# Small matmuls of the chunk loop placed between the large ones of the projection unit

### Which function is being tuned?

```
o1, o2 = GLA_K_WIDTH, 2 * GLA_K_WIDTH                 # 256, 512
q, k, v, log_a = ...                                   # from rmsnorm(x) @ w_in
# within a chunk
scores  = where(mask, einsum('nbhid,nbhjd->nbhij', q_t, k_t), 0.0)
o_intra = einsum('nbhij,nbhje->nbhie', scores, vb)
# from chunk to chunk
o     = einsum('bhid,bhde->bhie', q_c, state)
state = exp(dec)[..., 0, :, None] * state + einsum('bhjd,bhje->bhde', k_c, v_c)
# the same for the samples, which start from state_gla
z   = gelu(y5);  z = z * sigmoid(z @ w_glu + b_glu)
mix = concatenate([o, z], axis=-1) @ w_out             # the lower half of w_out, on z, is the projection unit's work
```

### What does the change do?

`gla_front` is split: the transpose (`gla_keys`) stays ahead of the unit, and the eight score matmuls are issued one at a time between the unit's 12 large matmuls, through a callback `small(j)` that `z_unit` calls ahead of its matmul j. The share j of n small matmuls is `range(n*j//12, n*(j+1)//12)`. From unit 16 on the samples' outputs and states are issued in the same way, inside units 16 to 19 and not between them. `so_done`, `skv_done` and `sc_done` are signalled by the last share, ahead of the unit's last large matmul. The waits and the operands are as before. The first two score blocks are computed ahead of the loop's units, as before.

```diff
--- before.py
+++ after.py
@@ -990,22 +990,30 @@
             read_wait(pe, "glu2")
             vs = V[0:32, NGC, :]
 
-            def gla_front(it):
-                p, c, b = it // NGC, it % NGC, it % 2
+            def share(n, j):
+                return range(n * j // 12, n * (j + 1) // 12)
+
+            def gla_keys(it):
+                p, c = it // NGC, it % NGC
                 pe.wait_ge(pair_ready, p + 1)
                 if it >= 1:
                     pe.wait_ge(kt_ready, it)
                 pe.transpose(ms[:, 0, 0:P], EE[p][:, c * GC:(c + 1) * GC], ident).then_inc(kt_done, 1)
-                pe.wait_ge(kx_ready, it + 1)
-                if it >= 2:
-                    pe.wait_ge(sc_ready, it - 1)
-                else:
-                    pe.wait_ge(sc_zero, 1)
-                for i in range(NBL):
+
+            def gla_front(it, j=None):
+                p, c, b = it // NGC, it % NGC, it % 2
+                if not j:
+                    pe.wait_ge(kx_ready, it + 1)
+                    if it >= 2:
+                        pe.wait_ge(sc_ready, it - 1)
+                    else:
+                        pe.wait_ge(sc_zero, 1)
+                for i in range(NBL) if j is None else share(NBL, j):
                     at, keys = (c * NBL + i) * 2 * BL, (i + 1) * BL
                     last = pe.matmul(glb[0:keys, GLB[b], i * 2 * BL:(i + 1) * 2 * BL], KX[:, b, i * GC:i * GC + keys],
                                      QM[p][:, at:at + 2 * BL], start=True, stop=True)
-                last.then_inc(sc_done, 1)
+                if j is None or j == 11:
+                    last.then_inc(sc_done, 1)
 
             def gla_back(it):
                 p, c, b = it // NGC, it % NGC, it % 2
@@ -1030,10 +1038,12 @@
                                      V[:, c, h * P:(h + 1) * P], start=True, stop=True)
                 last.then_inc(kv_done, 1)
 
-            def z_unit(u):
+            def z_unit(u, small=None):
 
                 j, c = u // 3, u % 3
                 n, col = STREAM["ez0"] + j // 2, j % 2 * 512
+                if small:
+                    small(0)
                 if u == 0:
                     pe.wait_ge(xl_done, SPLIT["o"])
                 if u % 6 == 0:
@@ -1042,6 +1052,8 @@
                     pe.wait_ge(ez_read, u - 1)
                 for k in range(4):
                     for i, (w, x) in enumerate(PASSES):
+                        if small and k + i:
+                            small(3 * k + i)
                         last = mm(z_bank(u), w[:, n % SLOTS, col + k * P:col + (k + 1) * P], XOPS[x](4 + k)[:, cols_of(c)],
                                   k == 0 and i == 0, k == 3 and i == 2)
                 last.then_inc(ez_done, 1)
@@ -1057,55 +1069,59 @@
                                      start=True, stop=True)
                 last.then_inc(sm_done, 1)
 
-            def sample_outputs(p):
-
-                if p == 0:
-                    pe.wait_ge(smc_ready, 1)
-                    pe.wait_ge(o_read, 2 * NGC)
-                pe.wait_ge(ss_in[p], 16)
-                for e in range(2):
-                    h, at = 2 * p + e, p * 64 + e * 32
-                    pe.matmul(glb[:, GLB[2], at:at + 32], vs[:, h * P:(h + 1) * P], SC[0:32, 0, at:at + 32],
-                              start=(h == 0), stop=False, skip_group_check=True)
+            def sample_outputs(p, j):
+
+                if j == 0:
+                    if p == 0:
+                        pe.wait_ge(smc_ready, 1)
+                        pe.wait_ge(o_read, 2 * NGC)
+                    pe.wait_ge(ss_in[p], 16)
+                    for e in range(2):
+                        h, at = 2 * p + e, p * 64 + e * 32
+                        pe.matmul(glb[:, GLB[2], at:at + 32], vs[:, h * P:(h + 1) * P], SC[0:32, 0, at:at + 32],
+                                  start=(h == 0), stop=False, skip_group_check=True)
                 two = glb[:, GLB[2], p * 64:(p + 1) * 64].rearrange("p (e n) -> p e n", e=2)
                 qs = QM[p][:, 2 * SEQ:2 * T].rearrange("p (e n) -> p e n", e=2)
-                for s in range(NB):
+                for s in share(NB, j):
                     last = pe.matmul(two[:, :, s * NS:(s + 1) * NS], SS[p][:, s, :], qs[:, :, s * NS:(s + 1) * NS],
                                      start=False, stop=(p == 1 and s == NB - 1), skip_group_check=True)
-                last.then_inc(so_done, 1)
-
-            def sample_states(p):
-
-                pe.wait_ge(smk_ready, p + 1)
-                pe.wait_ge(s_ready, 2 * NGC)
-                for s in range(NB):
-                    for e in range(2):
-                        h = 2 * p + e
-                        last = pe.matmul(glb[64 * e:64 * e + 64, GLB[SKV[p][s // 4]], (s % 4) * P:(s % 4 + 1) * P],
-                                         KX[0:32, p, s * P + 64 * e:s * P + 64 * e + 64], vs[:, h * P:(h + 1) * P],
-                                         start=True, stop=True)
-                last.then_inc(skv_done, 1)
+                if j == 11:
+                    last.then_inc(so_done, 1)
+
+            def sample_states(p, j):
+
+                if j == 0:
+                    pe.wait_ge(smk_ready, p + 1)
+                    pe.wait_ge(s_ready, 2 * NGC)
+                for n in share(2 * NB, j):
+                    s, e = n // 2, n % 2
+                    h = 2 * p + e
+                    last = pe.matmul(glb[64 * e:64 * e + 64, GLB[SKV[p][s // 4]], (s % 4) * P:(s % 4 + 1) * P],
+                                     KX[0:32, p, s * P + 64 * e:s * P + 64 * e + 64], vs[:, h * P:(h + 1) * P],
+                                     start=True, stop=True)
+                if j == 11:
+                    last.then_inc(skv_done, 1)
 
             s5_read_wait(pe, "ef3b")
+            gla_keys(0)
             gla_front(0)
             for it in range(2 * NGC):
                 if it + 1 < 2 * NGC:
-                    gla_front(it + 1)
-                if it:
+                    gla_keys(it + 1)
+                if it == 0:
+                    gla_front(1)
+                    read_wait(pe, "glu3")
+                elif it + 1 < 2 * NGC:
+                    z_unit(it - 1, lambda j: gla_front(it + 1, j))
+                else:
                     z_unit(it - 1)
-                else:
-                    read_wait(pe, "glu3")
                 gla_back(it)
             sample_scores()
             z_unit(15)
-            sample_outputs(0)
-            z_unit(16)
-            sample_outputs(1)
-            z_unit(17)
-            sample_states(0)
-            z_unit(18)
-            sample_states(1)
-            z_unit(19)
+            z_unit(16, lambda j: sample_outputs(0, j))
+            z_unit(17, lambda j: sample_outputs(1, j))
+            z_unit(18, lambda j: sample_states(0, j))
+            z_unit(19, lambda j: sample_states(1, j))
             pe.wait_ge(sst_ready, 4)
             pe.wait_ge(so_read, 1)
             pe.wait_ge(ez_read, 19)
```

### What did one profiled run look like?

One profiled execution on the slowest core, in us unless ns is written; L12 is line 12 of the kernel. 1 busy time (PEld: TensorE's weight loads), 2 busy tenths in 40 slices (PEclk: granted clock), 3 DMA queues, 4 the chain that ended last, 5 costly groups with the idle time before them and its releaser, 6 DMA issues.

```text
span 2137.9 us, 40075 instructions
## 1 busy us (share of the span) xinstructions
PE 2107.7 (99%) x15422; PEld 2041.8 (96%) x15422; DVE 1636.2 (77%) x2438; ACT 894.4 (42%) x1316; POOL 174.0 (8%) x151
## 2 busy tenths in 40 slices
PE   8999999999999999999999999999999999999998
PEld 8998788899999999999999999899999999999997
DVE  8886767598797787787768767658887877877866
ACT  5314551355334343343345555525443443343442
POOL 0000000001021020120100000000210210210201
PEclk9999999899999999999999999999999999999999
DMA  4333323331111111111111111011111111111112
GB/s 176 127 94 114 92 91 125 123 119 40 60 59 39 59 58 40 59 49 49 59 48 51 55 43 40 32 59 41 40 49 63 45 39 59 59 39 59 59 40 82
DMA packets 59139, 140.80 MB, mean 66 GB/s; under 512 B 6416, under 2 KB 30640, under 8 KB 59056
## 3 DMA queue, kind: packets, MB, share of 16 engines
q1 hardware_dynamic: 52720, 121.84, 17.1%
q0 software_dynamic: 3888, 14.16, 2.0%
q10 hardware_dynamic: 2448, 3.64, 0.5%
HBM read 120.62 MB, written 18.99 MB: 65 GB/s over the span
## 4 chain that ended last, share of the span: by engine, by line
PE 88%; DVE 7%; issue 2%; DMA 1%; ACT 1%; SPq 1%; DVEq 0%; POOL 0%; ACTq 0%; POOLq 0%
PE acc L757 26%; PE acc L1221 20%; PE acc L1166 19%; PE ms L1166 10%; PE ms L1221 7%; PE ms L757 3%; DVE TT L2154 2%; PE acc L1006 1%; DVE XL L2157 1%; DVE WL L2154 1%; DVE X L2154 1%; DMA WR<-in_w_mlp 0%; DVE XL L2154 0%; DVE HB L2157 0%; DMA WR<-in_w_stream 0%
## 5 line engine op out<-in xcount | busy, mean ns | idle before, releaser
L757 PE MATMUL acc<-XH,WH 128*128 128x352 f32 x1072 | 356.4, 332 | 9.8 <-ACT XP L1673 2.6
L757 PE MATMUL acc<-XL,WH 128*128 128x352 f32 x1072 | 346.4, 323 | 0.0
L757 PE MATMUL acc<-XH,WL 128*128 128x352 f32 x1048 | 339.6, 324 | 0.0
L1221 PE MATMUL acc<-HH,WH 128*128 128x264 f32 x1176 | 335.6, 285 | 0.0
L1221 PE MATMUL acc<-HL,WH 128*128 128x264 f32 x1176 | 335.2, 285 | 0.0
L1221 PE MATMUL acc<-HH,WL 128*128 128x264 f32 x1176 | 334.9, 285 | 0.0
L2154 DVE TENSOR_TENSOR X<-X,acc 128x528 f32<-128x528 f32 (+2 forms) x358 | 262.8, 750 | 61.2 <-PE acc L757 55.8
L2154 DVE TENSOR_TENSOR WL<-WR,WH 128x512 fp32r<-128x512 f32 (+1 forms) x195 | 160.0, 822 | 85.6 <-ACT WH L1398 60.8
L757 PEld LDWEIGHTS acc<-XH,WH 128*128 128x128 f32 x1072 | 203.2, 190 | 22.3 <-issue 15.7
L1221 PEld LDWEIGHTS acc<-HH,WH 128*128 128x128 f32 x1176 | 221.1, 188 | 1.8 <-DVE HB L2157 1.1
L1221 PEld LDWEIGHTS acc<-HH,WL 128*128 128x128 f32 x1176 | 221.4, 188 | 0.0
(11 more groups left out here) (468 smaller groups left out, 5174.8 us busy)
## 6 DMA issues: line engine op xcount, KB each, us to landing
WR<-in_w_mlp SPq DMA_DIRECT2D x64, 512.0 KB, 3.2
WD<-in_w_mlp SPq DMA_DIRECT2D x64, 512.0 KB, 3.3
WR<-in_w_stream POOLq DMA_DIRECT2D x27, 512.0 KB, 4.2
WR<-in_w_stream SPq DMA_DIRECT2D x24, 512.0 KB, 3.3
X<-in_x_t SPq DMA_DIRECT2D x8, 528.0 KB, 9.5
LA<-in_x_t SPq DMA_DIRECT2D x24, 176.0 KB, 2.4
xz_scratch<-LA SPq DMA_DIRECT2D x24, 176.0 KB, 1.8
X<-xz_scratch SPq DMA_DIRECT2D x8, 528.0 KB, 6.7
```

The lines of the kernel that those rows point to most:

```text
L757: return pe.matmul(out, lhs, rhs, start=start, stop=stop)
L1221: last = pe.matmul(B_PAIR[q][:, h, :], ring(w, at)[:, q * P:(q + 1) * P], x[:, h, :], start=p in (D_S1, D_A11, D_A12) and k == 0 and j == ...
```

### How fast was the old version?

| | before |
|---|---|
| median of 3 runs | 2137.48 us |
| lowest and highest | 2129.21 and 2141.83 us |
| profiled execution, own time | 2139.78 us |
| its span | 2137.9 us |
| granted TensorE clock, mean | 0.991 of full |
| TensorE matmul busy | 2107.7 us, 99% |
| VectorE busy | 1636.2 us, 77% |
| ScalarE busy | 894.4 us, 42% |

### Faster or slower?

The change made the kernel slower: 2170.65 us median (2168.28 to 2174.92, 4 runs) against 2139.65 us for the kernel before (2129.21 to 2142.93, 4 runs). The medians differ by 31 us.

What follows compares the result with a forecast made beforehand. The prediction took TensorE to bound the kernel and summed +2.8 (loop) - 7.5 (samples' units) + 1.4 (new wait) to about -3 us, so 2134.5 us. Range 2127 to 2146 us.

Steps and rivals of the forecast that it cites:

- the loop 2.8 us longer: Chunk loop: eight score matmuls per step put singly between large ones add about 0.2 us, over 14 steps +2.8 us.
- the samples' units 7.5 us shorter: Units 16 to 19 with their small matmuls: 26 us before, 18 us at full clock; entered as -7.5 us.
- a new wait of 1.4 us at the end: Before the head norms: VectorE additions of 1.28 us, formerly covered by unit 19, lie bare, +1.4 us.
- The price of a spread score matmul: Loop: first weight load hidden, 0.08 us for the second, 0.11 for the large load behind; 0.19 against 0.16 in a row.
- The clock in the samples' units: Units 16 to 19: mixing holds the clock at 1.00, somewhat likelier than not; if it falls, the sum is about +4 us.
- The rival that was named: Interleaved loop also falls to half clock, 14 units some 1.6 us more each, about 2160 us; chance of slower 0.11.

### Why was the prediction wrong?

The forecast was 2134.5 us, 3 us less than before, within 2127 to 2146: with the small matmuls of the chunk loop (the scores) and of the samples (outputs and states) put one by one between the 12 large ones of a projection unit, the loop 2.8 us longer, the samples' units 7.5 us shorter, a new wait of 1.4 us at the end. The kernel took 2170.65 us. Both of the first two terms failed.

**The main cause.** The spread small matmuls make TensorE stop where their weights take only 64 columns or fewer, or 32 rows: score matmuls of 16 to 64 weight columns, and states of 32 rows and 64 columns, beside large matmuls of 128 by 128. In the states' units the clock falls to half besides. With the same order but score matmuls of 128 columns the kernel took 2161.49 us and not 2170.65, though each of them loads more; with the samples' states also replaced by 128 by 128 matmuls (of other data, so without the states' results) it took 2145.33 us. So 25 of the 35 us by which the change is over the kernel before (2135.9 us in the fourteen runs beside these) go with the form of the small matmuls and not with their place. The Trainium skill states in "TensorEngine Tiling (Array Packing)", section Key Properties, that changing the tiling mode drains TensorE. The trace agrees, if weights of 64 columns or fewer count as another mode, which is a reading of these rows: the weight loader stands still for 0.17 to 0.22 us ahead of each narrow score load and not at all ahead of those of 80 columns and more, and for 0.17 us on either side of a state; a load of 32 rows by all 128 columns, in the samples' outputs, had 0.22 us ahead of it too.

**The price of a spread score matmul, the step that failed first.** The prediction put it at 0.19 us, against 0.16 us in a row, and the loop at +2.8 us. It took the first weight load of a small matmul as hidden behind the large one, whatever its width, reading this from score matmuls that follow each other and from one passage to a large one; a row of them, all eight in 1.3 us, enters the narrow form once, and the spread ones four times a step. For the four wide matmuls of a step 0.19 us was near (0.34 us from one to the next, less 0.16 us for the large one); the four narrow ones cost some 0.4 us each (0.56 less 0.16). A step took 5.76 us instead of 4.84, +0.92 and not +0.2 us. Of this 0.60 us went away with full width; the 0.32 us that stayed are the interleaving itself with the wider loads, not far from the forecast. With the scores alone spread, and the samples' matmuls between the units as before, the kernel was 16 us slower.

**The clock in the samples' units, the step that failed second.** The prediction gave units 16 to 19 a gain of 7.5 us, on the ground that the mixture would hold the clock at 1.00. This held for the half where the small matmuls have 128 by 128 weights: units 16 and 17 with the samples' outputs ran at 1.00 and took 8.9 us instead of 11.1. With the states, 32 rows by 64 columns, the clock fell to 0.50 after the first few of them and stayed there through unit 19: 27.5 us instead of 14.7. The stops alone would have cost too, for a large matmul and a state took 0.72 us at full clock and 0.39 us without the stop; 24 such gaps are 17.3 us, over the 14.7 us of before even had the clock held. The other 10 us of the 27.5 are then the price of the half clock (an estimate from the 0.72 us at full clock). What let the clock fall, the stops, the small part of the array that the states use or their values, the runs do not tell apart, since the run with full width changed them together.

**The new wait at the end was right in kind.** The VectorE additions on the last states lie bare before the head norms (the matmuls on the outputs that come next): from the start of TensorE's last large matmul to the head norms it is 1.45 us (438.00 to 439.45) where it was 0.29 us, so 1.2 us for a forecast 1.4. Not counted was that the head norms then run at half clock until 444 us: their 12 matmuls took 6.1 us instead of 4.2, for in the kernel before the clock rose while they ran.

**The rival that was named was the wrong one.** It let the loop fall to half clock and gave 2160 us. Only the loop's first steps stood at 0.50, for about 10 us and in the kernel before for about 7; the seven steps of the second pair of heads kept 1.00 and took their 5.76 us each at full clock. Nothing in the prediction stood for a cost of changing the form of the array, though the kernel before shows it in a small place in every step. Its timeline of PEld, the load of a transpose of 128 columns behind the state update's matmuls of 64 columns:

```profile
331.76 0.20 PEld L1029 LDWEIGHTS acc<-V,KTR 128*64 128x64 f32 x4
332.13 0.14 PEld L998 LDWEIGHTS ms<-cst,TT 128*128 128x128 f32 x1 [0.17 <-issue]
```

The loader is idle for 0.17 us and waits for nothing that the profile shows: a passage from 64 columns to 128.

### What carries over to other kernels?

Before small matmuls are placed between large ones, read the weight form of both in the rows (rows times columns): here the same form cost about 0.04 us each over a row of them (0.32 us for eight), and a narrow form 0.17 us or more of standstill each time, so keep matmuls of one narrow form together or, where the padding is free, fill them with zeros to full width. Small full-array matmuls spread among large ones can hold the clock where blocks of them let it fall: here spread ones ran at 1.00 in all four profiles that had them, and blocks of them were followed by 0.50 in both. And a consumer that had a whole unit to hide behind loses that cover when its producer is moved into the last unit.

### What did the runs show of the hardware that was not expected?

TensorE stood at 100% busy in the rows where the clock was 0.50, while its weight loader stood still for 0.63 of the 1.21 us of a large matmul and a state: a busy share of 99% shows neither the clock nor the stops. Streams of only 8 columns, with 128 by 128 weights and mixed with large matmuls, did not pull the clock down (1.00 from 402 to 411 us). In the kernel before, a block of the same 16 records in a row was followed by 0.50 in the next unit; with the scores alone spread the clock held through the first such block and the unit behind it and fell only after the second, so the block does not decide it alone. Widening the scores' weights, of 16 to 112 columns, to 128 made a loop step faster, by 0.60 us of 5.76.
